# A decoder layer's state-space and gating stage put into one block with the output projection, Y's trip through DRAM in two halves

**Profiler page.** How to read it: one execution, slowest core, us unless ns; L and a number is a source line. 1 busy time by engine, 2 the same in 40 slices (tenths; PEclk the granted TensorE clock), 3 DMA queues, 4 the chain that set the end, 5 groups by cost and what they waited for, 6 DMA issues and landing times.

```text
span 1153.4 us, 13525 instructions
## 1 busy us (share of the span) xinstructions
PE 1026.4 (89%) x4782; PEld 746.4 (65%) x4782; DVE 696.6 (60%) x1106; ACT 506.1 (44%) x722; POOL 319.6 (28%) x496
## 2 busy tenths in 40 slices
PE   7999999978998998666999958999999999996997
PEld 4555555545776766635877725877777777755885
DVE  0222222255777777754666547988888888864663
ACT  1333232343342333044222136888877878751111
POOL 0123333351739892100001112222222332210000
PEclk9999999997998999887999988999999999997999
DMA  9000000001100002627000486999999999764521
GB/s 351 27 24 23 24 23 5 5 5 20 37 2 1 1 2 76 146 74 248 37 37 32 163 281 220 357 373 363 360 357 355 355 364 372 298 255 183 177 97 55
DMA packets 72027, 178.27 MB, mean 155 GB/s; under 512 B 22563, under 2 KB 30822, under 8 KB 71942
## 3 DMA queue, kind: packets, MB, share of 16 engines
q1 hardware_dynamic: 54448, 155.14, 37.7%
q0 software_dynamic: 9776, 16.94, 4.0%
q10 hardware_dynamic: 7734, 5.31, 1.8%
HBM read 162.46 MB, written 31.07 MB: 168 GB/s over the span
## 4 chain that ended last, share of the span: by engine, by line
PE 31%; DMA 13%; DVE 5%; issue 3%; ACT 2%; POOL 0%; SPq 0%; POOLq 0%; ACTq 0%; DVEq 0%
DMA RQKV<-in_w_dram 9%; PE PS L1778 4%; PE PS L1780 4%; PE PS L1779 4%; PE PS L2033 3%; PE PS L2035 3%; PE PS L2034 3%; PE PS L1507 2%; PE PS L1509 2%; PE PS L1508 2%; DMA y_scratch<-R,sm 2%; PE PS L1773 1%; DMA R<-xf_scratch,sm 1%; PE PS L1479 1%; DMA tok_scratch<-sm,small 1%
## 5 line engine op out<-in xcount | busy, mean ns | idle before, releaser
L455 PE MATMUL PS<-R 128*128 128x480 f32 x336 | 138.9, 566 | 0.0
L1648 POOL DMA_INDIRECT y_scratch<-R,sm x32 | 49.4, 1544 | 225.3 <-ACT R L1665 209.0
L455 PEld LDWEIGHTS PS<-R 128*128 128x128 f32 x336 | 62.7, 190 | 65.8 <-issue 65.8
L742 ACT ACTIVATE R<-PS,small 128x128 f32<-128x128 f32 (+7 forms) x64 | 47.4, 741 | 118.3 <-DVE small L760 103.2
L812 PE MATMUL PS<-RQKV 96*128 96x512 f32 (+3 forms) x192 | 76.0, 507 | 2.1 <-PEq L80 2.1
L837 PE MATMUL PS<-RQKV,R 128*128 128x128 f32 x576 | 76.5, 279 | 1.2 <-DVE R L788 1.2
L1780 PE MATMUL PS<-R_r 128*128 128x512 f32 x192 | 75.8, 395 | 0.0
L1780 PE MATMUL PS<-RQKV_r,R_r 128*128 128x512 f32 x192 | 75.1, 391 | 0.0
L837 PEld LDWEIGHTS PS<-RQKV,R 128*128 128x128 f32 x576 | 70.9, 195 | 1.5 <-issue 1.4
L185 POOL TENSOR_TENSOR R<-R,small 128x768 f32<-128x768 f32 x15 | 27.1, 1810 | 150.0 <-DVE R L394 149.5
L1779 PE MATMUL PS<-RQKV_r 128*128 128x512 f32 x168 | 65.6, 390 | 0.0
(11 more groups left out here) (397 smaller groups left out, 2518.0 us busy)
## 6 DMA issues: line engine op xcount, KB each, us to landing
RQKV<-in_w_dram SPq DMA_DIRECT2D x84, 512.0 KB, 8.3
R<-in_w_dram SPq DMA_DIRECT2D x44, 512.0 KB, 6.4
RQKV<-in_w_dram SPq DMA_DIRECT2D x21, 1024.0 KB, 14.8
R<-in_w_dram SPq DMA_DIRECT2D x11, 1024.0 KB, 14.7
R<-in_x_dram SPq DMA_DIRECT2D x16, 512.0 KB, 5.2
RQKV<-y_scratch SPq DMA_DIRECT2D x16, 512.0 KB, 5.4
R<-in_w_in_dram SPq DMA_DIRECT2D x8, 720.0 KB, 11.1
R<-in_w_out_dram SPq DMA_DIRECT2D x4, 1024.0 KB, 12.2
```

The costliest lines, as they stand in the source:

```text
L455: last = pe.matmul(zp[c], xT[t % 2][:, k * P:(k + 1) * P], win[:, k, c * ZC:(c + 1) * ZC], start=k == 0, stop=k == KD - 1)
L1648: pool.indirect_dma_start(y_d, bass.IndirectOffsetOnAxis(ap=to_[:, e - 2:e - 1], axis=0), yb[e % 2], None, bounds_check=2 * S - 1, oob_is_ ...
```

**Timings so far.**

- median of 3 runs: 1155.03 us (1153.39 to 1156.79)
- the profiled execution's own time: 1155.12 us
- span of its trace: 1153.4 us
- mean granted TensorE clock: 0.958
- busy: PE / PEld / DVE / ACT / POOL: 89% / 65% / 60% / 44% / 28%
- attention ends, spatial block begins: 449.5 us
- next block begins (output projection): 522.4 us

**Computes.**

```python
def spatial_gating(z, ln_g, ln_b, w_s, b_s):
    z = jax.nn.gelu(z)
    u, v = z[..., :SG_WIDTH], z[..., SG_WIDTH:]
    v = layer_norm(v by group of 64 channels)
    w = w_s * tril
    mixed = jnp.einsum('gts,bcsgd->bctgd', w, vc) + b_s     # chunks of 128 positions
    return u * mixed

def s5_mixer(u, ...):
    # h_t = A h_(t-1) + B x_t, complex diagonal A, 16 groups x 64 states
    y = C_re h_re - C_im h_im + d_skip * x
    g = jax.nn.gelu(y)
    return g * jax.nn.sigmoid(g @ w_glu + b_glu)

# in reference(), SEQ = 1024, D_MODEL = 1024:
mix = jnp.concatenate([rms_norm(a, gm[:512]), rms_norm(g, gm[512:768]), rms_norm(s, gm[768:])], axis=-1)
h = h + mix @ w_out[i]
h = h + hierarchical_moe(rms_norm(h, ln2[i]), ...)      # 32 experts, top-2 in one group
h = h + jax.nn.sigmoid(h @ w_pg[i] + b_pg[i]) * (p[i] @ w_ple[i])
```

**Modification.** The spatial stage's five instruction streams become functions (s_sp, s_pool, s_act, s_dve, s_pe) that run at the head of the same block as the output projection, with no barrier and no clearing between the two; waits on single semaphores stand where the border was. To stay within the number of semaphores, several of them are joined into counters (from_dve, from_act, turned_psum, state_psum, x1_y, out_psum, gt_sig). Y is stored, loaded back and put through gelu in halves of 8 groups (128 channels), the gate products go by halves of the contraction, and the gate's last multiplication is cut in two. The loads of w_out blocks 2 to 7 wait for X's transfers; blocks 4 to 7 are split while TensorE makes Y, 2 and 3 after Y's stores; blocks 0 and 1 are loaded behind the first two tiles of x, once the gate products are done. The spatial-gating products no longer wait for Y's stores.

```diff
--- before.py
+++ after.py
+        def more_signals(letter, names, prefix=""):
+            for n in names:
+                s[prefix + n] = nc.alloc_semaphore(name=letter + "_" + n)
+                phase.append(s[prefix + n])
...
-        with nc.Block() as block:
-            @block.sync
-            def _(sp):
...
-                sp.wait_ge(s["sxs_stored"], 32)
-                load_x(sp, 0)
-                load_wout(sp, 2)
-                sp.wait_ge(s["ssb_psum"], 2)
-                load_wout(sp, 4)
-                sp.wait_ge(s["svvar"], 1)
-                load_wout(sp, 6)
-                sp.wait_ge(s["sy"], 2)
-                for j in range(0, LC, 2):
-                    sp.dma_start(ys_v[j], Y[j * C:(j + 1) * C, :, :]).then_inc(s["sys_stored"], 16)
-                sp.wait_ge(s["sys_stored"], 16 * LC)
-                sp.dma_start(GT, ys_d.rearrange("(f c) j k -> c f (j k)", f=2)).then_inc(s["syt_loaded"], 16)
-                sp.wait_ge(s["syt_loaded"], 16)
...
-                act.wait_ge(s["sy"], 2)
-                for j in range(1, LC, 2):
-                    act.dma_start(ys_v[j], Y[j * C:(j + 1) * C, :, :]).then_inc(s["sys_stored"], 16)
-                for k in range(2, KD):
-                    high_wout(act, k).then_inc(s["sw_hi"], 1)
-                act.wait_ge(s["syt_loaded"], 16)
-                act.activation(GT, GT, ACT.Gelu_apprx_tanh).then_inc(s["sgt"], 1)
...
-                for h in range(2):
-                    dve.wait_ge(s["sy_psum"], h + 1)
-                    dve.tensor_copy(Y[:, 8 * h:8 * h + 8, :], PS[:, 4 + 2 * h:6 + 2 * h, :].rearrange("p b (g k) -> p (b g) k", k=NC)).then_inc(s["sy"], 1)
-                for k in range(2, 4):
-                    dve.wait_ge(s["sw_hi"], k - 1)
-                    low_wout(dve, k).then_inc(s["sw_lo"], 1)
...
-                for m in range(2):
-                    dve.wait_ge(s["ssig"], m + 1)
-                    dve.tensor_tensor(sT[:, m, :].rearrange("p (k j) -> p j k", j=LC), GT[:, m, :].rearrange("p (j k) -> p j k", j=LC),
-                                      SIG[:, m, :].rearrange("p (j k) -> p j k", j=LC), ALU.mult).then_inc(s["sst"], 1)
...
-                pe.wait_ge(s["sys_stored"], 16 * LC)
-                pe.wait_ge(s["svn"], 1)
-                pe.wait_ge(s["sm"], 2)
...
-                pe.wait_ge(s["sgt"], 1)
-                pe.wait_ge(s["sy"], 2)
...
+        def store_y(eng, half, a):
+
+            eng.wait_ge(s["sx1_y"], half + 4)
+            for j in range(a, LC, 2):
+                eng.dma_start(ys_v[j][:, 8 * half:8 * half + 8, :],
+                              Y[j * C:(j + 1) * C, 8 * half:8 * half + 8, :]).then_inc(s["sys_stored%d" % half], 16)
+
+        def s_sp(sp):
...
+            sp.wait_ge(s["sxs_stored"], 32)
+            load_x(sp, 0)
+            sp.wait_ge(s["sx_loaded"], 16 * LC)
+            load_wout(sp, 2)
+            sp.wait_ge(s["sturned_psum"], 4)
+            load_wout(sp, 4)
+            sp.wait_ge(s["sfrom_dve"], 2)
+            load_wout(sp, 6)
+            store_y(sp, 0, 0)
+            sp.wait_ge(s["sys_stored0"], 16 * LC)
+            sp.dma_start(GT[:, 0, :], ys_d[0:P].rearrange("c j k -> c (j k)")).then_inc(s["syt_loaded0"], 16)
+            store_y(sp, 1, 0)
+            sp.wait_ge(s["sys_stored1"], 16 * LC)
+            sp.dma_start(GT[:, 1, :], ys_d[P:2 * P].rearrange("c j k -> c (j k)")).then_inc(s["syt_loaded1"], 16)
+            sp.wait_ge(s["syt_loaded0"], 16)
+            sp.wait_ge(s["syt_loaded1"], 16)
...
+            act.wait_ge(s["sstate_psum"], 2)
+            for k in range(4, KD):
+                high_wout(act, k).then_inc(s["sw_hi"], 1)
+            store_y(act, 0, 1)
+            store_y(act, 1, 1)
+            for k in range(2, 4):
+                high_wout(act, k).then_inc(s["sw_hi"], 1)
+            for f in range(2):
+                act.wait_ge(s["syt_loaded%d" % f], 16)
+                act.activation(GT[:, f, :], GT[:, f, :], ACT.Gelu_apprx_tanh).then_inc(s["sgt_sig"], 1)
+            bg = vec("b_glu")
+            for m in range(2):
+                act.wait_ge(s["sout_psum"], m + 5)
+                act.activation(SIG[:, m, :].rearrange("p (b n) -> p b n", b=2), PS[:, 4 + 2 * m:6 + 2 * m, :], ACT.Sigmoid,
+                               bias=bg[:, m:m + 1]).then_inc(s["sgt_sig"], 1)
+            act.activation(stat[:, 90:91], eps[:, :], ACT.Sqrt)
...
+            for h in range(2):
+                dve.wait_ge(s["sstate_psum"], h + 3)
+                dve.tensor_copy(Y[:, 8 * h:8 * h + 8, :], PS[:, 4 + 2 * h:6 + 2 * h, :].rearrange("p b (g k) -> p (b g) k", k=NC)).then_inc(s["sx1_y"], 1)
+                for k in range(4 + 2 * h, 6 + 2 * h):
+                    dve.wait_ge(s["sw_hi"], k - 3)
+                    low_wout(dve, k).then_inc(s["sw_lo"], 1)
...
+            for k in range(2, 4):
+                dve.wait_ge(s["sw_hi"], k + 3)
+                low_wout(dve, k).then_inc(s["sw_lo"], 1)
+            for m, k0, k1 in ((0, 0, NC), (1, 0, NC // 2), (1, NC // 2, NC)):
+                dve.wait_ge(s["sgt_sig"], m + 3)
+                dve.tensor_tensor(sT[:, m, :].rearrange("p (k j) -> p j k", j=LC)[:, :, k0:k1],
+                                  GT[:, m, :].rearrange("p (j k) -> p j k", j=LC)[:, :, k0:k1],
+                                  SIG[:, m, :].rearrange("p (j k) -> p j k", j=LC)[:, :, k0:k1], ALU.mult).then_inc(s["sst"], 1)
...
+            pe.wait_ge(s["sfrom_dve"], 5)
+            pe.wait_ge(s["sm"], 2)
...
+            pe.wait_ge(s["sx1_y"], 5)
+            for f in range(2):
+                pe.wait_ge(s["sgt_sig"], f + 1)
                 for m in range(2):
                     for b in range(2):
-                        for f in range(2):
-                            last = pe.matmul(PS[:, 4 + 2 * m + b, :], wglu[:, f, m * P:(m + 1) * P], GT[:, f, b * 512:(b + 1) * 512],
-                                             start=f == 0, stop=f == 1)
-                    last.then_inc(s["sglu_psum"], 1)
+                        last = pe.matmul(PS[:, 4 + 2 * m + b, :], wglu[:, f, m * P:(m + 1) * P], GT[:, f, b * 512:(b + 1) * 512],
+                                         start=f == 0, stop=f == 1)
+                    if f == 1:
+                        last.then_inc(s["sout_psum"], 1)
...
-        signals("d", tuple("x_loaded%d" % t for t in range(NT)) + (
+        more_signals("d", tuple("x_loaded%d" % t for t in range(NT)) + (
...
         def d_sp(sp):
-            load_wout(sp, 0)
             sp.dma_start(ln2b, row_bcast(ln2)).then_inc(s["dln2b_loaded"], 16)
...
             for t in range(NT):
                 sp.dma_start(h[:, t, :], x[t * P:(t + 1) * P, :]).then_inc(s["dx_loaded%d" % t], 16)
+                if t == 1:
+                    sp.wait_ge(s["sout_psum"], 6)
+                    load_wout(sp, 0)
...
         def d_pool(pool):
+            pool.wait_ge(s["sys_stored0"], 16 * LC)
+            pool.wait_ge(s["sys_stored1"], 16 * LC)
...
             def mix_squares(t):
                 a = 3 * (t % 2)
+                if t == 0:
+                    act.wait_ge(s["smixed"], SGG)
...
             def flip_s(t):
+                if t == 0:
+                    pe.wait_ge(s["sst"], 2)
+                    pe.wait_ge(s["smixed"], SGG)
+                if t == NT // 2:
+                    pe.wait_ge(s["sst"], 3)
...
             def out_product(t, half):
+
+                if t == 0 and half == 0:
+                    pe.wait_ge(s["sw_lo"], 6)
+                    pe.wait_ge(s["sw_lo"], 4)
...
             @block.tensor
             def _(pe):
+                s_pe(pe)
                 d_pe(pe)
                 e_pe(pe)
                 o_pe(pe)
```

More of the change, by code:

```diff
@@ L894, in low_wout @@
                                             wout_hi[:, k, :].bitcast(fp32), ALU.mult, ALU.subtract)
[L895 to L898, removed]
+        signals("s", ("from_act", "w_hi", "w_lo", "ws_loaded", "turned_psum", "from_dve", "xs_stored", "x_loaded", "tt_loaded",
+                  "tt_zero", "out_psum", "mixed", "state_psum", "m", "scan", "x1_y", "x2", "ys_stored0", "ys_stored1",
+                  "yt_loaded0", "yt_loaded1", "gt_sig", "st", "dve", "pool", "keep"), "s")
         xs_v = xs_d.rearrange("(g c) j k -> j c g k", c=C)
@@ new lines, in store_y @@
+        def store_y(eng, half, a):
[4 more added lines that the diff above has]
+        def s_sp(sp):
+            sp.dma_start(wsn, sg_w.rearrange("g t s -> t g s")).then_inc(s["sws_loaded"], 16)
+            sp.dma_start(wglu, w_glu.rearrange("(f p) n -> p f n", p=P)).then_inc(s["sws_loaded"], 16)
+            sp.dma_start(dT, ssm_d.rearrange("g c -> c g"), allow_slow_non_contiguous=True).then_inc(s["sws_loaded"], 16)
+            for f in range(2):
+                sp.wait_ge(s[("sfrom_dve", "sfrom_act")[f]], 1)
+                sp.dma_start(xs_d[f * P:(f + 1) * P].rearrange("c j k -> c (j k)"), XT[:, f, :]).then_inc(s["sxs_stored"], 16)
+            sp.wait_ge(s["sxs_stored"], 32)
```

(141 more changed lines are left out.)

141 lines of the change are left out of this document (removed).

**Effect.** Run time went down by 0.52%.

The changed kernel took 1146.03 us (median of 18 runs, 1140.23 to 1152.27) against 1152.65 us for the kernel before in the same comparison; the ratio is 0.9948 with a 95% interval of 0.9925 to 0.9970, so about 6.0 us less (3.5 to 8.6). Faster, as forecast; the forecast was 8.5 us less than a median of 1155.03 us, and its range of 1141.5 to 1151.5 us holds the median.

What follows compares the result with a forecast made beforehand. It took one serial chain from Y complete to the first flip and norm factors to bound the kernel, TensorE being busy behind it. Chain terms of 7.0 us plus 1.5 ahead gave about 8.5 us less: 1146.5 us, range 1141.5 to 1151.5.

Steps and rivals of the forecast that it cites:

- The chain: From Y complete (496.77) to first flip (522.46) and norm factors (524.47), steps run serially; time saved reaches the end nearly whole.
- Stores and load in halves: Y's trip through DRAM: about half of the 3.52 us of issues falls away, gelu about 1.7 us earlier.
- Half a gelu: Gelu after Y's load: of its 1.91 us only half stands behind the last load, 1.0 us saved.
- Gate products and sigmoids: Behind the gelu: of 7.13 us only the last half, 3.5 us, less about 1.0 us for queued sigmoids and multiplications.
- The last multiplication cut in two: End of the gate: only the first half of the 2.00 us multiplication stands before the first flip, 1.0 us saved.
- The border between the blocks: Between the spatial stage and output projection (520.88 to 522.46): it goes, 1.5 us saved.
- Table change and squares in the way: ScalarE, once the border is gone: its table change and two squares take back about 0.7 us.
- X ahead of w_out: Ahead of the chain: state products waited 3.46 us for X's transfers beside 3 MB of w_out; w_out second saves 1.5 us.
- the forecast's slower side: w_out behind X delays TT copies and all Y products by more than the halves give back: 1159 us; slower, chance 0.03.

**Why the prediction was right, and which of its steps were not.**

The forecast was 1146.5 us, 8.5 us less than before; measured were 1146.03 us and ratios of 0.9948 (0.9925 to 0.9970) and, in a second comparison, 0.9954 (0.9929 to 0.9980), so 5 to 6 us less. That the time was met to 0.5 us is partly luck: the forecast took its 8.5 us from 1155.03 us, the median of three runs, while in the comparison the kernel before took 1152.65. The gain was 2.5 us smaller than forecast.

**The main cause: Y goes through DRAM, gelu, gate products and gate in two halves.** With these halves alone undone, and the missing border and the moved w_out work kept, the kernel took 1.0013 times the time before (0.9994 to 1.0031): no gain is left. With the halves kept and the border between the stages put back, with w_out blocks 0 and 1 loaded first behind it as before, it took 0.9921 (0.9892 to 0.9951): the gain is whole. From Y complete to VectorE's first norm factors it was 27.7 us before, 20.0 and 21.8 us in two profiles of the changed kernel, and 29.1 us with the halves undone. Of the last, 3.0 us are not the longer trip but gate products that ran at a lower clock than before (10.09 us instead of 7.13).

**The chain was named rightly.** The forecast read a serial chain from Y's stores to the first flip of the gated output (its turning by TensorE), with a TensorE behind it that is busy 93.5 of 100 us, and took time saved there to reach the end whole. It did: from the first product of the output projection to the end it was 622.4 us before and 622.6 after.

**The terms of the chain, in their order** (first profile of the changed kernel):

- Stores and load in halves: forecast 1.7 us, measured 3.9 (from Y to the last gelu's start 11.8 us, now 7.9). The forecast only halved the issue time of the stores and kept the landings. But stores issued in 2.05 us instead of 3.5 were landed 4.5 us after Y instead of 7.0, and the half-size load and its wait took 3.4 us instead of 4.8.
- Half a gelu: forecast 1.0, measured 0.85 (1.91 to 1.06 us).
- Gate products and sigmoids: forecast 2.5 us net, measured 0.8 (from the last gelu's end to the last sigmoid's end 8.3 us, now 7.6). This step of the chain failed. The forecast took the products at their old pace, 7.13 us for 16, and so had half of them done before the last gelu. They took 8.58 us at a granted clock of 0.83, and 10.15 us at 0.70 in a second profile (1.00 is 2.4 GHz, 0.50 is 1.2 GHz, what lies between is a mean). The spatial-gating products, which no longer wait for Y's stores, run out 4.7 us before the first gate product, and TensorE idles. When it was given 3.6 us of useless products to do there, the gate products took 7.13 us at a clock of 1.00, and Y to first flip fell from 17.9 to 16.3 us, added work included. With the halves undone the idle time was 11.8 us and the gate products took 10.09 us, 3.0 us more than before the change; without these, its 29.1 us to the norm factors would be 26.1 (an estimate), ahead of the kernel before by about the border.
- The last multiplication cut in two: forecast 1.0, measured 0.7 us.
- The border between the blocks: forecast 1.5, measured 1.6 us in the first profile, and 1.7 us to the norm factors when it was put back. In the total it can't be told from nothing. But the changed order needs its absence: with the border back and w_out blocks 0 and 1 still loaded behind two tiles of x, ScalarE waited 8.0 us for them, the projection took 134.7 us instead of 128.7, and the kernel took 1.0016 times the time before (0.9994 to 1.0037).
- Table change and squares in the way: forecast 0.7 us back, measured 0.1.

Together 7.7 us against a forecast of 7.0 in the first profile, 5.9 us in the second. Two errors of opposite sign nearly cancelled.

**X ahead of w_out: forecast 1.5 us, measured 0.2 at the first Y product.** This term failed in two ways. The forecast put the state products' wait of 3.46 us for X's transfers down to the 3 MB of w_out beside them. But with w_out held back until X had landed, in seven profiles of the changed kernel and its variants, that wait was still 2.1 to 3.2 us, the slowest of X's eight transfers took 7.1 to 8.1 us from issue to landing where it had taken 8.2, and the state products began 0.2 to 1.2 us earlier in five of the profiles and not at all in two: most of the wait was never w_out's. Second, the TT copies (eight copies that build a matrix for the Y products), which the forecast named as the danger, shared the transfers with w_out and landed in 10.5 us at the median. They had taken 9.7 us in the kernel before, where the factor that GpSimd makes for the same products, ready at 32.1 us into the stage, came last; now it was ready at 29.3 and the copies came last. With w_out held back until they had landed they took 3.4 us, and the first Y product began 1.8 us earlier. The mechanism of the forecast's slower side was thus real and took back the term, without turning the sign. The page "DMA: Bandwidth & Descriptors" of the Trainium skill, section "Queues, rings and completion order", says that SyncE's and ScalarE's queues each own one ring on each of the same 16 DMA engines, which serve the queues in turn; the 3.4 and 10.5 us agree with that.

**The rest is clock, and chance.** In the first pair of profiles the Y products and copies took 1.3 us less, at a granted clock of 0.88 instead of 0.79, and attention, with the same instructions, ended 4.7 us earlier. Neither is shown to belong to the change. The variant with the useless products took as long for the Y products and copies as the kernel before (15.1 and 15.0 us), though it differs from the changed kernel only behind them. In eight profiles the stage after attention began at 444.2 to 444.8 us six times and at 449.6 and 449.8 us once each, the former of these in the kernel before and the latter in that same variant. The traces show where attention's difference arises: between 350 and 370 us the granted clock was 0.83 in the two late profiles and 1.00 in the six others, and the kernel before, 0.4 us behind at 348 us, was 4.4 us behind at 370. TensorE had idled some 2 us before that stretch in the late and in the early profile alike, and why the clock fell in the one and not in the other stays open. So 14.5 us between two profiles stood for 6 us of effect. The page "TensorE: Matmul & The Clock Gate" of the Trainium skill, section "What's actually happening", says that the throttled clock is the default state and that activity releases it; the runs agree, with 0.83 and 0.70 for the gate products behind an idle TensorE and 1.00 behind a busy one. That page also says that the number of slow products differs from run to run of the same kernel, as the 8.58 and 10.15 us do here.

**What to carry to other kernels.**

A trip through DRAM with a serial tail is shortened most by sending the first half while the second is still computed: not only the issues, but the landing of the stores and of the last load shrink. When work is pulled forward out of a wait, ask what the engine does in that wait afterwards; an idle TensorE started its next products at the lower clock and gave back 1.5 to 3 us here. A load order that is right without a barrier can be wrong with one, so judge the two together, and compare profiles only from a point behind the parts that the change leaves alone.

**What the runs showed of the hardware that was not expected.**

- Useless matrix products of 3.60 us made 16 products behind them shorter, from 8.58 us to 7.13, and the chain with them by 1.6 us.
- Eight copies between partitions, of 16 to 128 KB each, landed in 3.4 us at the median with the 3 MB of w_out held back and in 10.5 us beside them.
- Attention alone moved by 5 us between executions with unchanged instructions, nearly as much as the change was worth: over 20 us of it the granted clock was 0.83 in two profiles and 1.00 in six.
